# Who issues the DMA transposes: ScalarE, or SyncE among the weights' loads

### What does this kernel compute?

```python
def sq_relu_mlp(h, w1, w2):                 # two of them, D_FF = 8192
    z = jax.nn.relu(h @ w1)
    return (z * z) @ w2

# third layer, D_FF_2 = 5632
h = h + (jax.nn.silu(hn @ w_gate[layer]) * (hn @ w_up[layer])) @ w_down[layer]
```

### What was edited?

The issue of the transpose moves from ScalarE's step 2 to SyncE, between the loads of unit 6 and unit 7 of the chunk during which the turn takes place. SyncE's `chunk` gets the arguments `prev`, `to`, `n` and `apart`, so that it knows which chunk is turned. Operands, semaphores and waits of the transpose stay as they were.

```diff
--- before.py
+++ after.py
@@ -525,7 +525,15 @@
                 self.eng.dma_start(dst, src).then_inc(sems[f"raw{u % RAW_SLOTS}"], 16)
                 self.T.add("unit")
 
-            def chunk(self, kind, w, units=8, width=CH, lead=None, slot=None, prep=None, order=None, **_):
+            def bytes_turn(self, prev):
+
+                self.eng.wait_ge(sems["parted"], self.T.add("parted"))
+                nc.sync.dma_start_transpose(turned_bytes[prev.width][:].rearrange("p a (b t) -> p (a b) t", t=P),
+                                            tmp[:].rearrange("p m n -> p (m n)").bitcast(U16)
+                                            ).then_inc(sems["bytes_turned"], 16)
+
+            def chunk(self, kind, w, units=8, width=CH, lead=None, slot=None, prep=None, order=None,
+                      prev=None, to=None, n=0, apart=False, **_):
                 src, t0, col0 = w
                 if lead and lead.kind == "post":
                     self.T.add("x_ready", len(TILES))
@@ -538,10 +546,13 @@
                     k = each * (order[j] if order else j)
                     tiles = slice(t0 + k, t0 + k + each) if isinstance(t0, int) else bass.ds(t0 + k, each)
                     self.unit(src[:, tiles, cols], width)
+                    if prev and j == 6:
+                        self.bytes_turn(prev)
                     if prep is not None:
                         self.prepare(prep, j)
                     if slot is not None:
                         self.mix_at(slot + j)
+                return Pending("bytes", None, to, n) if apart else None
 
             def s5_params(self, step):
 
@@ -838,8 +849,6 @@
                             for k in ((0, 1) if n == 0 else (n + 1,)):
                                 self.load_gain(16 + k, i["final_g_2"][k * CH:(k + 1) * CH])
                         if prev and prev.kind == "bytes":
-                            if j == 2:
-                                self.bytes_turn(prev)
                             if j == 6:
                                 self.bytes_hi(prev)
                         elif j == at:
@@ -877,13 +886,6 @@
                     return Pending(kind, ps, to, width)
                 if kind in ("add", "set", "sum", "first") and ss:
                     self.unsquared = n
-
-            def bytes_turn(self, prev):
-
-                self.eng.wait_ge(sems["parted"], self.T.add("parted"))
-                nc.scalar.dma_start_transpose(turned_bytes[prev.width][:].rearrange("p a (b t) -> p (a b) t", t=P),
-                                              tmp[:].rearrange("p m n -> p (m n)").bitcast(U16)
-                                              ).then_inc(sems["bytes_turned"], 16)
 
             def bytes_hi(self, prev):
 
```

### Where does the old version spend its time?

One profiled execution on the slowest core, in us unless ns is written; L12 is line 12 of the kernel. 1 busy time (PEld: TensorE's weight loads), 2 busy tenths in 40 slices (PEclk: granted clock), 3 DMA queues, 4 the chain that ended last, 5 costly groups with the idle time before them and its releaser, 6 DMA issues.

```text
span 3134.2 us, 37778 instructions
## 1 busy us (share of the span) xinstructions
PE 3111.3 (99%) x14900; PEld 2586.4 (83%) x14900; DVE 1981.3 (63%) x2268; ACT 1561.8 (50%) x2157; POOL 277.7 (9%) x330
## 2 busy tenths in 40 slices
PE   9999999999999999999999999999999999999999
PEld 8788888888888888888888887788888888888887
DVE  6678755656555778676665656668975555555555
ACT  6666544434444669554443434563455444444344
POOL 0000000000000020011820008820000000000000
PEclk9999999999999999999999999999999999999999
DMA  7455686868677555677786967777655766676674
GB/s 244 143 160 170 188 213 184 215 200 208 195 196 220 171 182 186 215 189 207 189 214 186 217 192 219 246 237 220 200 156 174 207 204 194 198 204 195 189 213 155
DMA packets 396145, 618.43 MB, mean 197 GB/s; under 512 B 100368, under 2 KB 112064, under 8 KB 395968
## 3 DMA queue, kind: packets, MB, share of 16 engines
q1 hardware_dynamic: 324016, 592.60, 61.1%
q10 hardware_dynamic: 71952, 23.42, 6.1%
HBM read 587.09 MB, written 11.01 MB: 191 GB/s over the span
## 4 chain that ended last, share of the span: by engine, by line
PE 92%; DVE 4%; DMA 2%; ACT 1%; issue 1%; SPq 0%; ACTq 0%; DVEq 0%
PE pair L2299 28%; PE pair L2301 27%; PE pair L2300 27%; PE pair L2447 2%; PE misc_ps L2447 2%; DVE lo L1408 1%; DMA turned_bytes<-tmp 1%; PE misc_ps L2453 1%; PE pair L2453 1%; PE turn_ps L2330 1%; DMA scratch_c<-c_out 1%; PE pair L2728 0%; ACT hi L684 0%; DVE stg L1518 0%; PE misc_ps L2634 0%
## 5 line engine op out<-in xcount | busy, mean ns | idle before, releaser
L1408 DVE TENSOR_TENSOR lo<-raw,hi 128x1024 fp32r<-128x1024 f32 x1084 | 1337.1, 1245 | 727.8 <-ACT hi L684 720.0
L684 ACT ACTIVATE hi<-raw 128x1024 fp32r<-128x1024 f32 x1084 | 1133.0, 1058 | 1039.7 <-PE pair L2301 955.8
L2299 PE MATMUL pair<-hi,xt_hl 128*128 128x512 f32 (+1 forms) x2556 | 1003.7, 393 | 7.4 <-ACT stg L714 4.9
L2301 PE MATMUL pair<-lo,xt_hl 128*128 128x512 f32 (+1 forms) x2556 | 993.1, 389 | 0.0
L2300 PE MATMUL pair<-hi,xt_hl 128*128 128x512 f32 (+1 forms) x2556 | 992.4, 388 | 0.0
L2299 PE MATMUL pair<-hi,ht_h 128*128 128x512 f32 x1504 | 587.4, 391 | 2.1 <-ACT stg L714 2.1
L2300 PE MATMUL pair<-hi,ht_l 128*128 128x512 f32 x1504 | 586.0, 390 | 0.0
L2301 PE MATMUL pair<-lo,ht_h 128*128 128x512 f32 x1504 | 585.9, 390 | 0.0
L2299 PEld LDWEIGHTS pair<-hi,xt_hl 128*128 128x128 f32 x2556 | 480.5, 188 | 113.6 <-ACT stg L714 7.5
L2301 PEld LDWEIGHTS pair<-lo,xt_hl 128*128 128x128 f32 x2556 | 480.3, 188 | 100.0
L2300 PEld LDWEIGHTS pair<-hi,xt_hl 128*128 128x128 f32 x2556 | 480.7, 188 | 94.7
(11 more groups left out here) (358 smaller groups left out, 2056.8 us busy)
## 6 DMA issues: line engine op xcount, KB each, us to landing
raw<-in_mlp_w SPq DMA_DIRECT2D x512, 512.0 KB, 4.6
raw<-in_w_gate SPq DMA_DIRECT2D x88, 512.0 KB, 4.4
raw<-in_w_up SPq DMA_DIRECT2D x88, 512.0 KB, 4.4
raw<-in_w_down SPq DMA_DIRECT2D x88, 512.0 KB, 4.6
raw<-in_even_w_in SPq DMA_DIRECT2D x68, 512.0 KB, 4.3
raw<-in_odd_w_in SPq DMA_DIRECT2D x64, 512.0 KB, 4.1
raw<-in_w_in SPq DMA_DIRECT2D x64, 512.0 KB, 4.6
raw<-in_even_w_out SPq DMA_DIRECT2D x32, 512.0 KB, 4.2
```

The costliest lines, as they stand in the source:

```text
L684: nc.scalar.activation(hi[:, r], raw[:, slot], ACT.Copy).then_inc(sems["hi_ready"], 1)
L1408: nc.vector.tensor_tensor(lo[:, r], raw[:, slot], hi[:, r].bitcast(F32), ALU.subtract).then_inc(sems["lo_ready"], 1)
L2299: nc.tensor.matmul(to, xh[:, t0 + k, tok], h[:, k], start=s, stop=False)
L2301: mm = nc.tensor.matmul(to, xh[:, t0 + k, tok], l[:, k], start=False, stop=e)
```

### How fast was the old version?

| | before |
|---|---|
| median of 3 runs | 3134.6 us |
| the profiled execution | 3135.99 us, of which the span of its instructions 3134.2 us |
| TensorE (PE) busy | 3111.3 us, 99% |
| VectorE (DVE) busy | 1981.3 us, 63% |
| ScalarE (ACT) busy | 1561.8 us, 50% |
| GpSimd (POOL) busy | 277.7 us, 9% |
| packets of the DMA queue that SyncE issues on (q1) | 592.60 MB, 61.1% of 16 engines' span |
| packets of the queue that ScalarE issues on (q10) | 23.42 MB, 6.1% |

### What was predicted before the run?

The prediction took PE, busy for 99% of the span, as the bound. Its terms, -3.8 + 9.7 + 4.0 = +9.9 us, gave 3145.9 us for the profiled execution and 3144.5 for the median, range 3132 to 3170.

### Did it help?

The edit hardly moved the run time (+0.40%).

| | before | after |
|---|---|---|
| median | 3134.97 us (6 runs) | 3147.99 us (6 runs) |
| ratio, 95% interval | | 1.0040 (1.0027 to 1.0053) |
| span of the profiled execution | 3134.2 us | 3147.7 us |

The change makes the kernel 13 us slower. First the transposes themselves, all 32 of them: issue on SyncE's queue (ns min/median/max), and the time from issue to landing.

A forecast was written before the change was run, and what follows sets the result against it.

The forecast's parts named there:

- late turns: Both MLPs: with the transpose landing early on SyncE's queue, the join never waits and PE's 3.8 us of waits go.
- 0 for 28 ordinary chunks: Ordinary chunks: unit loads held behind the transpose still land in time, so they cost 0.
- C's loads: Last group, chunks 1 to 3: S5's C lands late behind the transpose, 5.0 us each, 15.0 in all, net +9.7.
- The stores cost PE nothing any more: Last group: `scratch_c` stored 3.1 us later, less than PE's 5.0 already lost; the earlier 5.3 us of waits go.
- B's loads: Group 0 of the second MLP, once: S5's B behind transpose and unit 7 makes PE start late, +4.0 us.
- The rival of late loads everywhere: Each of 28 chunks pays for loads behind a slow transpose: +28 to +112 us, 3172 to 3257; chance 0.13.
- No difference: Whole kernel: transfers take what they took, C's loads and B at their low ends, about 3134.6 us; chance 0.20.
- faster: All three kinds of PE wait go (-9.1 us), C under 0.9 us a chunk, B nothing: 3125.5 to 3128; chance 0.05.

The follow-up runs named there:

- x4: Changed kernel, but ScalarE issues the transposes in its step 2 while SyncE still waits for `parted` between units 6 and 7: 3180.93 us, 1.0139.
- x3: Changed kernel with S5's C loads (last group) and B loads (second MLP) both issued ahead of the transposes: 3141.66 us, 1.0020.
- x6: x3 plus the stores of `scratch_b` and `scratch_c` moved ahead of the transposes, behind unit 6, in the last group: 3121.49 us, 0.9958.
- x1: Changed kernel with only S5's C loads issued ahead of the transpose in chunks 1 to 3 of the last group: 3145.65 us, 1.0034.
- x7: Kernel before the change, with only the stores of `scratch_b` and `scratch_c` moved behind unit 6: 3127.70 us, 0.9978.
- x8: Changed kernel with B's loads ahead, but ScalarE issues the last group's three transposes and SyncE doesn't wait there: 3129.53 us, 0.9980.

### Why was the prediction right, point by point?

The direction and the place were right: 3144.5 us was forecast and 3147.99 measured, +9.9 against +13.0. That the sum is so close is in part luck, as the points on B and on the clock show.

- **The transpose lands early, and late turns stop costing.** Right: 3.7 us, and of PE's waits for late turns in the MLPs none is left. My reason was half right. The prediction gave both the loads held back and their place behind the transpose in its queue; x4 has the first without the second, and there it lands in 13.0 us.
- **0 for 28 ordinary chunks.** Right. Units 7 and 8 reached ACT at 548.29 and 549.63, where I had 549.2 and 550.5. 41 of ACT's 44 waits for loads, 85.8 us, cost PE nothing; the other three, 9.8 us, are those near B.
- **C's loads, 5.0 us in each of three chunks.** Right: 4.58, 5.42 and 5.61, 15.6 us in all.
- **The stores cost PE nothing any more.** Nearly right in this kernel (1.5 us is left in the last group), because PE is waiting for C anyway. But they were a cost of the same size just under it: with C out of the way PE waits 15.6 us there (x3), which the stores' move ends (x6). Counted from the transpose's issue, the store of `scratch_c` is issued 3.5 us later than before, for which I had 3.1. I had not counted that it then lands more slowly, behind three unit loads: in 7.6 us (median), before in 5.9.
- **B's loads, +4.0.** The price came out, 4.0 between x1 and x3, but by luck. I had priced the wait alone at 4.0, and it is 2.17 us: ACT gets unit 8 13.0 us after the issue of the transpose, where the prediction had 14.8, mostly since the second load of B took 3.82 us to issue and not 5.07. The rest is 1.6 us of half clock, which the prediction didn't have.
- **What the sum lacked** is the clock. I priced PE's waits at their length; each of the four long ones brought a stretch at 1.2 GHz with it, 5.1 us more than before. Without it the waits add up to 10.2, next to the 9.9 of the forecast, but two errors cancel in that: the last group has 11.8 instead of 9.7, B 2.2 instead of 4.0. With it, the waits add up: 15.6 + 1.5 + 2.2 - 3.8 - 5.3 + 5.1 = 15.3, against 13.5 between the two spans. The 1.8 us by which this is too much are not accounted for row by row.

The rival of late loads everywhere did not come about on one queue; x4 is near what it described, with two. "No difference" and "faster" fell with C's order. The time that I gave for "no difference", 3134.6, doesn't follow from its own terms: 1.3 for the last group and 1 for B on top of the 3134.6 of before are 3136.9, which is still within its 6.3 us. x6 shows that "faster" was there to be had, 13.6 us, of which 6.2 belong to this change.

### What carries over to other kernels?

A DMA that waits for an engine is a gate in its queue. Before it is moved into one, list everything behind it up to the point where the queue would have run on anyway, and ask of each item when its reader wants it; here unit loads had time, and four small loads and two stores had none. Fix them all at once: with one out of the way the next takes its place (x1, x3), and only the last of three edits turned 0.2% slower into 0.4% faster. Then measure that last edit without the change too: more than half of the gain was the stores' own (x7).

On an engine that is busy for 99% of the time, look at the clock behind each wait: a wait of 2.17 us cost 1.6 us more in the changed kernel, while two of 2.1 us in x8 cost nothing more. So allow a margin for it, and don't add it to every wait.

### What did the runs show of the hardware?

- A 2-byte DMA transpose of 512 KB lands in 3.7 us (median) when the 512 KB loads stand behind it in the same queue, and in 13.0 us (median) when loads issued at the same moment are on the other queue (x4). The issuer matters by more than its own time of issue. The Trainium skill ("DMA: Bandwidth & Descriptors", section "Issuing engines are not separate DMA queues") states that DMAs started by different engines interleave on the same 16 DMA engines, and that starting them on several engines saves only the time of initiating them. x4 against the changed kernel differs in the issuer of the transposes, not in what SyncE waits for, and is 33 us slower: choosing the issuer changed more than the time of initiating. The measurement decides here.
- TensorE ran at 1.2 GHz after waits as short as 1.79 us (x7), 2.09 us (before) and 2.17 us (after, at 1388 us). After waits of 2.11 and 2.14 us in x8, and of 2.41 to 2.68 us in x1, it stayed at 2.4 GHz. So the length of a wait alone doesn't tell whether the clock falls; what does, these runs don't show.
